# Modulating a core's own tokens in pairs of tiles and quarters of the channels, in a hybrid decoder layer on eight cores

**Profile.** The page is one execution under the profiler, slowest core; times in us unless marked ns, Lnnn a source line. Parts: engine busy times, 40 slices in busy tenths (PEclk is TensorE's granted clock), DMA queues, the critical chain, the costliest instruction groups (busy, mean ns, idle before and its releaser), DMA issues.

```text
span 2318.6 us, 35757 instructions; the slowest of 8 cores (2282.6 to 2318.6 us)
## 1 busy us (share of the span) xinstructions
PE 1952.1 (84%) x12630; PEld 1088.1 (47%) x12630; DVE 902.9 (39%) x2007; ACT 512.9 (22%) x1050; POOL 300.4 (13%) x390
## 2 busy tenths in 40 slices
PE   1238678999898988876696899999999998999997
PEld 1214334445455554433243466666666664444443
DVE  2304331212636455563565343334444332122157
ACT  1102330112333333330355211111111111000012
POOL 1101001001001110001455011111100111001000
PEclk9998889999898999887898999999999999999998
DMA  9978649836888886458226655778825556558475
GB/s 192 188 105 147 127 63 105 108 46 83 124 162 130 146 136 120 86 120 204 82 105 127 109 73 67 100 101 105 105 36 73 73 73 137 96 110 161 108 169 208
DMA packets 327741, 267.34 MB, mean 115 GB/s; under 512 B 59720, under 2 KB 312456, under 8 KB 321544
## 3 DMA queue, kind: packets, MB, share of 16 engines
q0 software_dynamic: 273104, 157.33, 52.9%
q1 hardware_dynamic: 54464, 107.74, 14.8%
HBM read 379.05 MB, written 43.31 MB: 182 GB/s over the span
## 4 chain that ended last, share of the span: by engine, by line
PE 66%; DMA 12%; DVE 9%; issue 5%; ACT 3%; another core or an unknown queue 3%; POOL 1%; DVEq 1%; ACTq 0%; POOLq 0%; SPq 0%
PE ps L874 28%; PE ps L927 14%; PE ps L613 9%; PE ps L596 7%; DMA R<-w_ada 5%; DMA R<-w_in 2%; PE ps L739 2%; PE ps L518 2%; DMA D<-w_down 2%; DMA R<-w_out 1%; DMA R1b<-w_ada 1%; DVE stt L956 1%; ACT uT L1650 1%; DVE xn L966 1%
## 5 line engine op out<-in xcount | busy, mean ns | idle before, releaser
L927 PE MATMUL ps<-D,zT 128*128 128x512 bf16 (+1 forms) x1584 | 347.0, 380 | 6.5 <-DMA D<-w_down 6.5
L613 PE MATMUL ps<-uT,R 128*128 128x364 bf16 x1920 | 343.7, 338 | 0.0
L874 PE MATMUL ps<-uT,WC 128*128 128x364 bf16 x1728 | 267.9, 316 | 0.0
L874 PE MATMUL ps<-uT,WB 128*128 128x364 bf16 x1728 | 267.9, 316 | 0.0
L613 PEld LDWEIGHTS ps<-uT,R 128*128 128x128 bf16 x1920 | 191.6, 103 | 132.3 <-issue 33.5
L927 PEld LDWEIGHTS ps<-D,zT 128*128 128x128 bf16 (+1 forms) x1584 | 154.9, 99 | 198.3 <-issue 21.3
L874 PEld LDWEIGHTS ps<-uT,WC 128*128 128x128 bf16 x1728 | 167.0, 97 | 99.4
L874 PEld LDWEIGHTS ps<-uT,WB 128*128 128x128 bf16 x1728 | 166.7, 97 | 98.9
L596 PE MATMUL ps<-R,uT 128*128 128x512 bf16 (+1 forms) x576 | 137.5, 396 | 24.2 <-ACT uT L1650 24.2
L1517 DVE TENSOR_SCALAR abuf<-abuf,small 128x4 f32<-128x4 f32 x44 | 10.1, 229 | 305.1 <-ACT abuf L1912 305.1
L507 PE MATMUL ps<-identb,xn 128*128 128x128 bf16 (+1 forms) x416 | 36.4, 258 | 100.9 <-DVE xn L966 59.9
(11 more groups left out here) (310 smaller groups left out, 2267.7 us busy)
## 6 DMA issues: line engine op xcount, KB each, us to landing
R<-w_ada POOLq DMA_DIRECT2D x32, 1024.0 KB, 23.7
WB<-w_up POOLq DMA_DIRECT2D x18, 1024.0 KB, 12.6
WC<-w_up POOLq DMA_DIRECT2D x18, 1024.0 KB, 14.2
XT<-xp SPq DMA_DIRECT2D x16, 1024.0 KB, 10.2
R<-w_in POOLq DMA_DIRECT2D x16, 1024.0 KB, 20.2
C0f<-C SPq DMA_DIRECT2D x64, 256.0 KB, 4.3
o_sC<-C0f SPq DMA_DIRECT2D x64, 256.0 KB, 3.5
R<-w_in POOLq DMA_DIRECT2D x24, 512.0 KB, 10.9
```

The source lines that it names most:

```text
L613: m = e.matmul(PSt[bank][:, 0:bn], lhsT=WT[SLOT[u]][:, k, c0:c0 + 128], rhs=uT[:, k, b0:b0 + bn], start=(k == 0), stop=(k == KC - 1))
L874: m = e.matmul(PSt[bank][:, 0:bn], lhsT=WT[SLOT[u]][:, k, c0:c0 + 128], rhs=uT[:, k, b0:b0 + bn], start=(k == 0), stop=(k == KC - 1))
L927: m = e.matmul(PSt[bank][0:rows, :], lhsT=zT[:, g * 11 + k, col_of(t):col_of(t) + rows], rhs=WT[SLOT[u]][:, k, :], start=(g == 0 and k == ...
```

**Timings so far.**

| | us |
|---|---|
| time, median of 3 (2314.81 to 2315.43) | 2314.93 |
| time of the profiled execution | 2320.13 |
| its span on the slowest core (core 7) | 2318.6 |
| spans of the eight cores | 2282.6 to 2318.6 |
| busy: TensorE matmul | 1952.1 (84%) |
| busy: VectorE | 902.9 (39%) |
| busy: ScalarE | 512.9 (22%) |

**Computes.**

```python
mod = jax.nn.silu(c) @ w_ada + b_ada
sh1, sc1, g1, sh2, sc2, g2 = jnp.split(mod, 6, axis=-1)
u = _layernorm(x) * (1.0 + sc1) + sh1          # 2048 channels
p = u @ w_in
bg, cg, hc, q, k, v, o, gates = jnp.split(p, cuts, axis=-1)
...
C_new = dc * C + einsum('bhs,bhsd,bhse->bhde', wc, kk, vv)   # keys weighted, times values
```

**Change tried.**

- The modulation of the own tokens was done for four tiles (512 columns) at once, all 16 channel blocks, after groups 15 and 23. Now it is done for two tiles (256 columns) at once, in quarters of four channel blocks, one quarter after each of the groups 10 to 23, and two after group 24. The waits of TensorE go by pairs of tiles, and the first step of the own gates (after group 25) gets a wait for the last pair.
- `weigh_keys` for group n was done by VectorE in its turn n - 1, ahead of that turn's key eviction. Now it is done in turn n - 2, behind the eviction and the gates, and ahead of the layer norm.
- The eviction of a half-unit `ah` of group n (`ada_columns`) was done in VectorE's turn n, and is now done in turn n + 1.

```diff
-MOD_AT = {15: 0, 23: 1}
+MOD_AT = {}
+for _p, _n in enumerate((10, 14, 18, 22)):
+    for _q in range(4):
+        MOD_AT.setdefault(_n + (_q if _p < 3 else min(_q, 2)), []).append((_p, _q))
...
 # TensorE, gates, step 0
                 if grp == "pre":
                     e.wait_ge(wg_in.h, wg_in.at("wg"))
+                else:
+                    e.wait_ge(ac.h, ac.at(("mod_main", 3)))
...
 # TensorE, groups
             if kind == "main" and h == 0 and t < 9:
-                e.wait_ge(ac.h, ac.at(("mod_main", (t - 1) // 4)))
+                e.wait_ge(ac.h, ac.at(("mod_main", (t - 1) // 2)))
...
 # VectorE, groups
         for n in range(NKV):
-            if n + 1 in UPRE_AT:
-                weigh_keys(*UPRE_AT[n + 1])
             kv_out(n)
...
-            if n in AH_AT:
-                ada_columns(("ah", AH_AT[n]))
+            if n + 2 in UPRE_AT:
+                weigh_keys(*UPRE_AT[n + 2])
+            if n - 1 in AH_AT:
+                ada_columns(("ah", AH_AT[n - 1]))
             if n in XT_AT and XT_AT[n] == 0:
                 misc_input()
             if n in LN_AT:
...
 # ScalarE
-        def modulate_main(part):
-
-            for m in range(4 * part + 1, 4 * part + 5):
-                drained(("xT", "main", m, 1))
+        def modulate_main(part, q):
+
+            for m in range(2 * part + 1, 2 * part + 3):
+                for half in range(2):
+                    drained(("xT", "main", m, half))
             if part == 0:
-                for i in range(8):
-                    drained(("ada", i))
-            v = uT[:, :, MC0 + 512 * part:MC0 + 512 * part + 512]
-            for k in range(KC):
+                drained(("ada", q))
+                drained(("ada", 4 + q))
+            v = uT[:, :, MC0 + 256 * part:MC0 + 256 * part + 256]
+            for k in range(4 * q, 4 * q + 4):
                 e.activation(out=v[:, k, :], in_=v[:, k, :], func=AF.Identity, bias=modT[:, 0, k, 0:1], scale=modT[:, 1, k, 0:1]).then_inc(*step(("mod_main", part)))
...
-            if n in MOD_AT:
-                modulate_main(MOD_AT[n])
+            for part, q in MOD_AT.get(n, ()):
+                modulate_main(part, q)
```

**Estimate beforehand.** In the key/value groups other engines were taken to stop TensorE: modulation, late `kwr` tiles, weights. Gains of 20, 5 to 8 and 1 to 3 us, less 1 to 3, sum to about 26 us: 2289 us, range 2278 to 2303.

**Outcome.** The edit saved 1.2% of the run time.

The kernel with the change took 2287.79 us (median; range 2281.81 to 2304.72), the kernel before 2315.43 us (2314.81 to 2319.99) in the same comparison: a ratio of 0.9877, 95% interval 0.9853 to 0.9902. The profiled execution took 2287.79 us too, with spans of 2246.8 to 2286.2 us, the longest on core 5. (In one of the five runs with the change, and in four of those of the experiments, one die ran at a lower clock: ranges, ratios, mean spans and profiles leave these runs out, medians have them in, and without its one the median here is 2285.3 us.)

A forecast was written before the change was run, and what follows sets the result against it.

The forecast's parts named there:

- The modulation hides but for about 4 us: Key/value groups: of TensorE's 24.2 us modulation wait, about 3 us stays ahead of group 18, 1 us at group 25.
- An instruction of 256 columns: ScalarE modulation: sixty-four instructions of 256 columns, estimated at 0.40 to 0.53 us each, 26 to 34 us in all.
- The earlier weighing: VectorE: weighing no longer behind a layer norm, so earlier `kwr` saves 5 to 8 of TensorE's 9.7 us wait.
- Fewer pauses: TensorE, key/value groups: fewer pauses may make first groups quicker, worth 1 to 3 us.
- The half-unit columns: Half-unit columns evicted a turn later: claimed to give nothing of their own.
- Weights that come no sooner: Later work should start earlier by as much as TensorE gains, less 1 to 3 us for weights coming no sooner.
- ScalarE falls behind, and each quarter delays an eviction: Strongest way to slower: 34 us of modulation in sight instead of 24.2, giving 2325 us; chance of slower 0.03.

**Why the prediction was right, and which of its terms were too small.**

The main cause: TensorE no longer waits for the modulation and for the weighed keys. Over the whole key/value stage, from the first key/value matmul to the first matmul of the query groups, the modulation's wait fell from 24.3 to 6.5 us and the weighed keys' from 17.0 to 0.5 us (means of the eight cores). Together that is 34.3 us of the 36.8 us by which the stage became shorter (357.6 to 320.8). The small remainder is the difference of two effects: TensorE needed some 6 us less for the same work (busy 299.8 us before, 293.4 after, at a mean granted clock of 0.92 and 0.95), and its other waits, most of them for weights, grew by some 4 us (25.9 to 30.2). On core 5, before:

```profile
PE ps L596 <- ACT uT L1650: 24.2, 2, 12.3
PE ps L584 <- DVE kwr L1105: 17.1, 9, 4.4
PE ps L596 <- DMA R<-w_in: 16.8, 2, 13.4
```

After, on the same core, the modulation's wait is 4.4 and 1.7 us, the weighed keys' 0.5 us and that for these weights 14.1 us. With only the modulation changed the stage was 19.9 us shorter, with only the weighing changed 15.2 us, 35.1 together; with both and the half-unit columns put back it was 36.0 us shorter, with all of it 36.8 us. So the two parts add, and each is shown by itself.

Point by point:

- *The modulation hides but for about 4 us, a gain of 20.* Right in kind, and a little too good: on core 5 6.1 us stayed, the gain was 18.1. The two places were those that were named, the fourth quarter ahead of group 18 (4.4 us, forecast 3) and the gates at group 25 (1.7, forecast 1).
- *An instruction of 256 columns takes 0.40 to 0.53 us, 26 to 34 us in all.* The length of one was too low, the sum right. One takes 0.587 us; the estimate bent a cast of 256 columns (0.374 us) to an instruction that also takes a scale and a bias per channel. But those in a row overlap: four took 2.08 us, 0.52 each, and all 64 kept ScalarE busy for 33.1 us, where the 32 of 512 columns took 22.8. The Trainium skill, ScalarE: Activation LUTs, section "What ACT_TABLE_LOAD costs", gives 186 ns and 0.833 ns for each column, and some 93 ns for every scale or bias that is read per partition; by that page an estimate is 585 ns for one of 256 columns and 798 for one of 512, and the traces agree (587 and 800).
- *The earlier weighing gives 5 to 8 us.* This is the term that was mis-sized most, by 10 us: the wait fell by 16.5 us (17.0 to 0.5, means). Two faults: the waits were read from 250 us on, where 9.7 us of them lie on core 7, though the stage begins there at 158 us and the trace shows 17.2 us from 200 us on; and a remainder was kept back for no reason that a row gave. Moved ahead of the layer norm, the weighing came late only once, by 0.5 us.
- *Fewer pauses give 1 to 3 us of quicker groups.* Too small: TensorE's busy time in the stage fell by 6.4 us (means), on core 5 3.5 us of it in the key/value matmuls of full tiles (220.3 to 216.8). Most of it comes with the many short waits for weighed keys: with the weighing alone it fell by 4.7 us, with the modulation alone by 1.4.
- *The half-unit columns (256 columns of `w_ada`, evicted a turn later) give nothing of their own.* Right: with them put back in their turn the stage took 321.6 us instead of 320.8.
- *Weights that come no sooner take 1 to 3 us off.* Perhaps too little, but open. In the stage, TensorE's waits for weights of `w_in` grew from 20.0 to 22.7 us (means; they scatter by some 10 us from core to core). Behind the stage the cores took 1.4 to 5.3 us longer in all five profiles of changed kernels than in the one of before (1787.4 us), 5.2 and 3.1 us in the two of the whole change. With one profile of before, a cost of that size isn't shown.
- *ScalarE falls behind, and each quarter delays an eviction.* It did not. In the stage, after, TensorE waited for ScalarE only in the two places above, 6.1 us on core 5, and never for an evicted bank. Nor did the pieces hold up the layer norm, whose square root is on ScalarE: with the modulation alone changed, the wait for weighed keys behind it was 17.1 us, on core 4, where it had been 17.1.

So the forecast time of 2289 us lay 1 us from the measured 2287.79, on a sum of 26 us that was 11 us short of the stage's gain: the weighing was counted 10 us and the quicker groups 4 us too small, the modulation 2 us too large. The time is that of the slowest of eight cores, and in those runs that core fell less than the mean: the mean span went from 2299.4 us in the profile before to 2263.3 us over the runs after, 36 us. On the slowest core of the profile after, what follows the stage took 1807.6 us, on that of the profile before 1794.9; why is open. With the half-unit columns put back, in another comparison, the time fell by 41 us (0.9823, 0.9804 to 0.9842). The mechanism was right; that the time came so close is part luck.

**What to carry to other kernels.**

Read a wait over the whole stage in which it can occur, from the stage's first instruction, before you price its removal. Where several engines go through one list of turns, a short piece of work that another engine will need in one of the next turns should stand ahead of its own engine's long job, not behind it: here 0.3 us of weighing, each time behind a layer norm, held TensorE for 17 us in nine waits. A block that one engine does at a boundary may grow by almost half in its own busy time (22.8 to 33.1 us) and still save most of its wait, if it is cut into pieces that fit between the groups.

**What the runs showed of the hardware.**

Cutting a ScalarE instruction from 512 to 256 columns saved 27% of its time, not half (800 to 587 ns). In a row they overlap, and the saving is the same share: sixteen of 512 columns took 11.4 us, 0.71 each, four of 256 columns 2.08 us, 0.52 each.

Some waits of TensorE were followed by a slow group, and the granted clock shows it. Windows of core 5 (window, length; busy us of PE, PEld, DVE, ACT and POOL with counts; granted clock, DMA share, GB/s): before, the group behind the first modulation (a wait of 12.3 us), one behind a wait of 2.6 us for weighed keys, and one behind such a wait of 1.6 us; then, after the change, the group behind the 4.4 us wait for the modulation.

```profile
264.50:269.50 5.00, 4.96 (x21) 2.13 (x22) 0.00 (x0) 0.00 (x0) 0.00 (x0) 0.73 0.01 3
277.60:282.80 5.20, 5.20 (x22) 2.07 (x20) 0.07 (x1) 0.14 (x1) 0.00 (x0) 0.69 1.17 187
299.30:302.80 3.50, 3.50 (x21) 1.68 (x19) 0.29 (x1) 0.36 (x1) 0.00 (x0) 1.00 0.16 22
```

```profile
253.10:259.50 6.40, 6.36 (x20) 2.40 (x21) 0.00 (x0) 0.00 (x0) 0.00 (x0) 0.57 1.05 190
```

A group at full clock takes 3.5 us, and the one behind the wait of 1.6 us did. Behind 2.6 us a group took 5.2 us at a mean clock of 0.69, behind 12.3 us 4.9 us at 0.73, and behind 4.4 us 6.3 us at 0.57: means between the two levels, 1.2 and 2.4 GHz. So these three waits were followed by 1.4 to 2.9 us more that no wait row shows, and the longest of them was followed by the smallest loss.
